# Three stretches reordered on one core: the end of a gate, mirrored transposes, and the tail of attention

### Which function is being tuned?

```python
# end of the first block
gate = jax.nn.sigmoid(rms_norm(h, ple_pre_g[i]) @ w_ple_gate[i])
e = p[i] @ w_ple_proj[i]
h = h + rms_norm(gate * e, ple_post_g[i])
...
# second block, per layer
q, k, v, hy, g = jnp.split(h @ w_in[layer], PROJ_SPLITS, axis=-1)
attn = latent_attention(q, k, v, kc, vc)
hyo = hyena_mix(hy, ...)          # short convolution, product, long convolution by spectra
x_mix = merge_branches(attn, hyo, g, w_o_attn[layer], w_o_hyena[layer], w_out[layer])
# merge_branches:
merged = g_attn * (attn_out @ w_o_attn) + g_hyena * (hyena_out @ w_o_hyena)
return merged @ w_out
```

### What does the change do?

The sum of squares leaves the last gate chunk and follows the first two spectrum tiles. The weight split of gate chunk 2 moves on ScalarE into the last chunk's iteration, after the squares of chunk 2 and ahead of the last sigmoid, and on VectorE behind the last product. In layer 1 the mirrored transposes stand behind input chunk 5, and their copy is issued an iteration later. In both layers Hyena's first output chunk is made in halves of two tiles, each after the transposes of one of the last two attention units; its second chunk waits for the last attended head only ahead of its third tile. The copies of attended heads wait for one head each, and the weight split of the first output chunk moves ahead of the last PT copy on ScalarE and the last attended copy on VectorE. Three semaphores are merged into others.

```diff
 act (gate):
-                if j == 2:
-                    split_w(None, FIRST["ple_gate"] + j + AHEAD)
+                if j == 3:
+                    embedded_squares(2)
+                    split_w(None, FIRST["ple_gate"] + 2 + AHEAD)
                 act.wait_ge(S("pg"), j + 1)
                 act.activation(PG[...], GU[...], ACT.Sigmoid).then_inc(S("pg_sig"), 1)
-                if j:
+                if j in (1, 2):
                     embedded_squares(j - 1)
 act (second block):
-                    if q == 5:
+                    if q == 5 + layer:
                         for g in range(GROUPS[layer]):
                             turned_out(g)
...
                 for u, (grp, h) in enumerate(units):
+                    if layer == 0 and u == len(units) - 2:
+                        late_rows(MAIN + HALVES, MROW1)
                     if u and u + 1 < len(units):
                         exps(u + 1)
+                    if u == len(units) - 1:
+                        split_w(None, FIRST[f"oh{layer}"] + AHEAD)
...
-                if layer == 0:
-                    late_rows(MAIN + HALVES, MROW1)
-                act.wait_ge(S("b_o"), u0 + len(units))
                 for k in range(KT):
+                    act.wait_ge(S("b_o"), u0 + len(units) - NH2 + k + 1)
                     act.activation(A2HI[:, k, 0:nt], QKV[:, k, 0:nt], ACT.Copy).then_inc(S("a2_hi"), 1)
                 for j in range(2):
                     c = FIRST[f"oh{layer}"] + j
-                    split_w(None, c + AHEAD)
+                    if j == 1:
+                        split_w(None, c + AHEAD)
 dve (gate):
-                if j == 2:
-                    split_w(None, c + AHEAD)
+                if j == 3:
+                    embedded(2)
...
-                if j:
+                if j in (1, 2):
                     embedded(j - 1)
             embedded(3)
+            split_w(None, FIRST["ple_gate"] + 2 + AHEAD)
             norm_row(7, 2)
 dve (attention's end):
+                split_w(None, FIRST[f"oh{layer}"] + AHEAD)
                 attended(len(units) - 1)
...
-                for j in range(2):
-                    split_w(None, FIRST[f"oh{layer}"] + j + AHEAD)
+                split_w(None, FIRST[f"oh{layer}"] + 1 + AHEAD)
 pe (gate):
-                    if j == 3:
-                        norm_sums(7, 2, SQ1, range(4))
...
-            norm_sums(7, 2, SQ1, range(4, 6))
             spectrum_tile(0)
-            spectrum_tile(1, range(1))
-            norm_sums(7, 2, SQ1, range(6, KT))
-            spectrum_tile(1, range(1, 2))
+            spectrum_tile(1)
+            norm_sums(7, 2, SQ1)
             spectrum_tile(2, range(1))
             norm_rows(7)
 pe (layer 1, within and behind an input chunk):
-                        if q == 5:
-                            turned(0)
-                        elif q == 6:
+                        if q == 6:
                             forward(0)
...
+                    if layer == 1 and q == 5:
+                        turned(0)
 pe (attention's end):
+                def hyena_tiles(j, ts):
+                    c = FIRST[f"oh{layer}"] + j
+                    for t in ts:
+                        for k in range(HT):
+                            last = product(PS[:, 4 * j + t, 0:nt], *weights(c, t, k, 4 * P), HHI[:, k, 0:nt], HLO[:, k, 0:nt],
+                                           k == 0, k == HT - 1)
+                    return last
...
+                    last_two = u - len(units) + 2
...
+                    if last_two >= 0:
+                        if last_two == 0:
+                            chunk_ready(None, FIRST[f"oh{layer}"])
+                            pe.wait_ge(S("hh_lo"), HT * (layer + 1))
+                            if layer == 0:
+                                pe.wait_ge(S("mod_row"), 2)
+                        last = hyena_tiles(0, (2 * last_two, 2 * last_two + 1))
+                        if last_two == 1:
+                            last.then_inc(S("pe_done"), 1)
                 values(len(units) - 1)
-                for j in range(2):
-                    if j == 0:
-                        pe.wait_ge(S("b_o"), u0 + len(units))
...
+                chunk_ready(None, FIRST[f"oh{layer}"] + 1)
+                hyena_tiles(1, range(2))
+                pe.wait_ge(S("b_o"), u0 + len(units))
+                hyena_tiles(1, range(2, 4)).then_inc(S("pe_done"), 1)
 semaphores: bias_in is counted on bias_out, nsink on hg
```

More of the change, by code:

```diff
@@ L682, in _ @@
                 src = bass.AP(tensor=bias_rows.tensor, offset=8 * b * 384, ap=[[1, P], [384, 8], [1, TX]])
-                pool.dma_start(BIAS[b][:, :, :], src).then_inc(S("bias_in"), 16)
+                pool.dma_start(BIAS[b][:, :, :], src).then_inc(S("bias_out"), 16)
             def tap_weights(layer):
@@ L1384, in embedding_rows @@
                 dve.wait_ge(S("in_bias"), 64)
-                dve.tensor_scalar(SINK[:, 1, :], SINK[:, 0, :], -1.0, None, ALU.mult).then_inc(S("nsink"), 1)
+                dve.tensor_scalar(SINK[:, 1, :], SINK[:, 0, :], -1.0, None, ALU.mult).then_inc(S("hg"), 1)
             def context(part):
@@ L1484, in score_maxima @@
                     dve.wait_ge(S("a_mx"), 2 * g + 2)
-                    dve.wait_ge(S("nsink"), 1)
+                    dve.wait_ge(S("hg"), 1)
                     sinks = over_tiles(SINK[:, 1, 4 * g:4 * g + 4], 2)
@@ L1509, in mixed_lo @@
                                       AHI1[:, 2 * g:2 * g + 2, :].bitcast(F32), ALU.subtract).then_inc(S("act_lo"), 2)
-                dve.wait_ge(S("bias_in"), 32)
+                dve.wait_ge(S("bias_out"), 48)
                 scores_in(0)
@@ L2590, in _ @@
                         values_turned()
-                values(len(units) - 1)
-                for j in range(2):
-                    if j == 0:
-                        pe.wait_ge(S("b_o"), u0 + len(units))
[L2596 to L2600, removed]
+                    if last_two >= 0:
[7 more added lines that the diff above has]
+                            last.then_inc(S("pe_done"), 1)
+                values(len(units) - 1)
+                chunk_ready(None, FIRST[f"oh{layer}"] + 1)
+                hyena_tiles(1, range(2))
+                pe.wait_ge(S("b_o"), u0 + len(units))
+                hyena_tiles(1, range(2, 4)).then_inc(S("pe_done"), 1)
                 def mix(i, m):
```

### What does the profiler show before the change?

One profiled execution on the slowest core, in us unless ns is written; L12 is line 12 of the kernel. 1 busy time (PEld: TensorE's weight loads), 2 busy tenths in 40 slices (PEclk: granted clock), 3 DMA queues, 4 the chain that ended last, 5 costly groups with the idle time before them and its releaser, 6 DMA issues.

```text
span 1892.6 us, 27472 instructions
## 1 busy us (share of the span) xinstructions
PE 1838.1 (97%) x11306; PEld 1562.0 (83%) x11306; DVE 1005.4 (53%) x1198; ACT 798.1 (42%) x1004; POOL 142.8 (8%) x125
## 2 busy tenths in 40 slices
PE   7999999999998999999999999999999999999998
PEld 6779895888996788768888788888887878988898
DVE  5756465587665565553434423223227675566654
ACT  6444445554444533554323422222226445355553
POOL 3000111200003210100000100000001010000000
PEclk9999999999998999999999999999999999999999
DMA  9996477677542422333224233422354422556651
GB/s 284 300 272 225 155 241 274 209 215 201 191 150 68 129 89 67 100 123 108 89 89 115 75 111 89 110 89 95 123 227 151 134 68 90 178 146 188 180 198 67
DMA packets 296030, 284.38 MB, mean 150 GB/s; under 512 B 8853, under 2 KB 273700, under 8 KB 290814
## 3 DMA queue, kind: packets, MB, share of 16 engines
q1 hardware_dynamic: 293802, 278.05, 46.7%
q0 software_dynamic: 1904, 4.89, 0.8%
q10 hardware_dynamic: 227, 0.06, 0.0%
HBM read 280.71 MB, written 2.12 MB: 149 GB/s over the span
## 4 chain that ended last, share of the span: by engine, by line
PE 89%; DVE 4%; ACT 3%; POOL 2%; issue 1%; DMA 1%; ACTq 0%; DVEq 0%; SPq 0%
PE PS L1893 20%; PE PS L1895 19%; PE PS L1894 19%; PE PS L1938 13%; PE PS L1939 6%; PE PS L2496 2%; PE PS L2074 1%; POOL X L695 1%; PE PS L2482 1%; PE PS L2586 1%; POOL SQ L673 1%; ACT WHI L757 1%; PE PS L2089 1%; PE PS L2462 1%; PE PS L2445 1%
## 5 line engine op out<-in xcount | busy, mean ns | idle before, releaser
L1227 DVE TENSOR_TENSOR WLO<-RAW,WHI 128x2048 fp32r<-128x2048 f32 x209 | 484.6, 2320 | 343.6 <-ACT WHI L757 343.3
L757 ACT ACTIVATE WHI<-RAW 128x2048 fp32r<-128x2048 f32 x209 | 398.7, 1909 | 261.1 <-PE PS L1895 241.7
L1893 PE MATMUL PS<-AHL,WHI 128*128 128x512 f32 (+1 forms) x1424 | 490.4, 344 | 4.1 <-DVE AHL L1335 2.0
L1894 PE MATMUL PS<-AHL,WHI 128*128 128x512 f32 (+1 forms) x1424 | 483.0, 339 | 0.0
L1895 PE MATMUL PS<-AHL,WLO 128*128 128x512 f32 (+1 forms) x1424 | 482.9, 339 | 0.0
L1938 PE MATMUL PS<-AHL,WHI 128*128 128x512 f32 x1056 | 379.0, 402 | 4.3 <-DVE AHL L1335 2.4
L1893 PEld LDWEIGHTS PS<-AHL,WHI 128*128 128x128 f32 x1424 | 272.1, 191 | 39.6 <-issue 8.2
L1939 PE MATMUL PS<-AHL,WLO 128*128 128x256 f32 x1056 | 298.1, 282 | 0.0
L1894 PEld LDWEIGHTS PS<-AHL,WHI 128*128 128x128 f32 x1424 | 272.3, 191 | 29.5 <-issue 1.2
L1895 PEld LDWEIGHTS PS<-AHL,WLO 128*128 128x128 f32 x1424 | 272.1, 191 | 29.2
L1938 PEld LDWEIGHTS PS<-AHL,WHI 128*128 128x128 f32 x1056 | 200.6, 190 | 63.1 <-issue 14.4
(11 more groups left out here) (300 smaller groups left out, 1878.6 us busy)
## 6 DMA issues: line engine op xcount, KB each, us to landing
RAW<-in_w_in_dram SPq DMA_DIRECT2D x98, 512.0 KB, 4.5
RAW<-in_ffn_w_gu_dram SPq DMA_DIRECT2D x88, 512.0 KB, 6.4
RAW<-in_w_gate_up_dram SPq DMA_DIRECT2D x88, 512.0 KB, 5.0
MRAW<-in_w_mod_dram SPq DMA_DIRECT2D x32, 1024.0 KB, 7.2
RAW<-in_ffn_w_down_dram SPq DMA_DIRECT2D x44, 512.0 KB, 4.2
RAW<-in_w_down_dram SPq DMA_DIRECT2D x44, 512.0 KB, 4.1
RAW<-in_w_out_dram SPq DMA_DIRECT2D x24, 512.0 KB, 4.5
RAW<-in_w_o_attn_dram SPq DMA_DIRECT2D x16, 512.0 KB, 4.3
```

Of the source, the lines that this page charges most:

```text
L757: act.activation(WHI[:, c % RING, :], RAW[:, c % RING, :], ACT.Copy).then_inc(S("hi_done"), 1)
L1227: dve.tensor_tensor(WLO[:, c % RING, :], RAW[:, c % RING, :], WHI[:, c % RING, :].bitcast(F32), ALU.subtract)\
L1893: pe.matmul(out, whi, xhi, start=first, stop=False, skip_group_check=shared)
L1894: pe.matmul(out, whi, xlo, start=False, stop=False, skip_group_check=shared)
```

### How long did it take before?

| what | value |
|---|---|
| time, median of 3 runs | 1891.81 us (1891.29 to 1893.36) |
| profiled execution, its own time | 1894.35 us |
| its span | 1892.6 us |
| TensorE matmul busy | 1838.1 us (97%) |
| VectorE busy | 1005.4 us (53%) |
| ScalarE busy | 798.1 us (42%) |
| GpSimd busy | 142.8 us (8%) |
| mean granted TensorE clock | 0.989 |

### Faster or slower?

Change in run time: -1.3%.

| | before | after |
|---|---|---|
| median time | 1891.9 us (1891.29 to 1893.36) | 1867.88 us (1866.69 to 1870.94) |
| profiled execution, its own time | 1894.35 us | 1866.69 us |
| its span | 1892.6 us | 1864.9 us |
| TensorE matmul busy | 1838.1 us (97%) | 1823.1 us (98%) |
| mean granted TensorE clock | 0.989 | 0.997 |

The ratio is 0.9874, 95% interval 0.9857 to 0.9892: the change takes about 24 us away (20 to 27). TensorE makes the same 11306 matmuls in both; 15 us of its busy time went. Fewer of them ran at the low clock, which by an estimate can account for most of that: with the mean clocks of the table, (1 - 0.989) x 1892.6 = 20.8 us of full clock were missing before and (1 - 0.997) x 1864.9 = 5.6 us after. How much it did account for was not measured.

What follows compares the result with a forecast made beforehand. TensorE, 97% busy, was taken to bound the kernel. Gate 10.5, transposes 4 and tails 4.5 us sum to 19 us, less 1 us for new waits, giving 1873 us, range 1867 to 1880.

Steps and rivals of the forecast that it cites:

- The gate: End of the last gate chunk: removing the sum that waits for delayed squares starts the normalised branch earlier, 10.5 us, all on the path.
- the slow clock: Behind the gate's stall: chunk's second half took 6.1 us at clock 0.52 instead of about 3, spectrum matmuls ran at 0.77.
- The transposes: Layer 1's mirrored transposes, moved behind a chunk: 2.7 us wait for GpSimd and about 1.4 us of slow clock saved, 4 us.
- The attention tails: Ends of attention, both layers: Hyena tiles fill about 4.0 us of PT waits and 1.0 us for the last head, 4.5 us.
- The allowance of 1 us for new waits: Whole kernel: 1 us taken off the 19 us sum of gains for waits that the change might add.
- The strong other side: Moved splits delay sigmoid, root and last PT copies, about 2 us at four places; removed stalls reappear: about 1896 us; slower, 0.01.
- the merged semaphores: Semaphore merges across the change: claimed that they should cost nothing.

### Why was the prediction right, and where its sizes were off?

The forecast was 1873 us, with 1867 to 1880 as the range; 1867.88 us was measured, at the range's low end. The mechanism was right at all three places: the end of the gate, the mirrored transposes of layer 1, and the attention tails of both layers. The main cause of the gain is the gate: its edit alone took the kernel from 1892.4 to 1877.4 us (ratio 0.9930, 0.9913 to 0.9948), and in the traces 12.1 of the 22.7 us that the edited places give are there. The sizes were too small for the gate (by 1.6 us) and the tails (by 2.0 us), and an allowance of 1 us was not needed. These errors all point the same way and come to 4.6 us, most of the 5.1 us between 1873 and 1867.88 us, which is why the time lies at the edge of the range.

- **The gate, forecast 10.5 us, measured 12.1 us.** The claim was that a sum inside the last chunk held TensorE for squares that a weight split had delayed, that the matmuls behind the stall ran at the low clock, and that all of this lay on the path. All three hold. With the sum taken out but the splits left, the stretch from chunk 2 to the normalised branch shrank from 27.8 to 19.6 us; with the splits moved as well to 15.7 us. With the waits left as they were and TensorE kept busy in them by useless matmuls it was 23.6 us, so in the trace before 4.2 us were the clock's. The remaining 7.9 us are the waits and the order, the sums' own 1.2 us in the queue behind the spectrum matmuls included. The term was too small by 1.6 us: the branch was placed at 600.5 us on the old time axis, where 599.35 follows from the trace after (597.39 plus the 1.96 us that this trace ran ahead), and 10.5 us were counted where 611.5 less 600.5 is 11.
- **The clock's share is not a constant.** With the gate's code of before and only the other edits made, the same stretch took 24.9 us, since the spectrum matmuls ran at 1.00 that time. The gate's gain is 12.1 us against the one trace and 9.2 us against the other. The timed interval (10 to 16.5 us) takes in 12.1 but not 9.2, which is one execution. The kernel of before with both waits filled by useless matmuls was only 1.5 us faster by its times (0.4 slower to 3.4 faster), so the division into 4.2 and 7.9 us is that of the traces and not shown for the average run. The forecast took the slow clock of the one trace before for a fixed part of the gain; that the times bear out a gain of that size is in part luck.
- **The transposes, forecast 4 us, measured 4.1 us.** Of that 2.7 us are the wait for GpSimd, which now passes during the chunk that comes first; GpSimd ends 0.06 us before the transposes begin, so the chunk's 2.9 us of matmuls were just enough. The rest, 1.4 us forecast, hangs on the clock too: in the run with only the gate's sum taken out the wait was still 2.7 us, but the clock behind it stayed at 1.00, and that stretch was 1.3 us shorter than before without any edit there. That the term came out to 0.1 us is in part luck.
- **The attention tails, forecast 4.5 us, measured 2.6 us in layer 0 and 3.9 us in layer 1, 6.5 us.** The waits listed there before were 1.9 us (0.69, 0.69 and 0.52) and 3.1 us (1.46, 1.11 and 0.52). Each tail won 0.7 to 0.8 us more than the waits that the list names. The step that was mis-sized is that listed idle time was taken as all that a stall costs. From the start of one matmul to the start of the next, the three steps with a wait took 0.96, 0.96 and 0.90 us in layer 0 and 1.73, 1.38 and 0.90 us in layer 1, 0.9 us per tail more than the list, which counts only from the end of the matmul before. The value matmuls themselves gave 0.2 us more per tail (in layer 1 the two groups of eight took 1.99 us behind a wait and take 1.89 us now). The new steps between Hyena's and attention's matmuls cost 0.45 and 0.34 us. That adds up to the 2.6 and 3.9 us.
- **The allowance of 1 us for new waits was not needed.** With the splits moved into the tails TensorE has no wait left there. In layer 1 ScalarE's is done at 1555.9 us, and the last PT copy then still waits for its transposes until 1558.2 us. The split on VectorE behind the gate ended at 595.07 us, ahead of the root at 595.29 us.
- **The strong other side, 1896 us by delays from the moved splits in line with sigmoid, root and PT copies, did not come about,** for the reason just given: at the places looked at the engine had more slack than the split needed. Its working does not come out either: four delays of 2 us on 1891.8 us would be about 1900 us.
- **What stays open.** The four places add up to 22.7 us, the median moved by 24.0 us, with 20 to 27 us as interval. The 5 us by which the profiled executions differ elsewhere belong to no edit that the runs could single out: 250 matmul pairs of the last FFN took 86.67 us with the whole change, with the gate's edit alone and with nothing but useless matmuls added to the kernel before, and 88.33 us in the kernel before, with the other edits alone and with only the gate's sum taken out. The transposes and the two tails were run together only, so their shares are read from the traces. That the merged semaphores cost or give anything was not tried by itself.

### What carries over to other kernels?

A wait that TensorE takes in the middle of a dense stretch can be dearer than its own length: look at the steps from start to start and at the granted clock of the stretch behind it, and fill the wait with work that is ready. Real work won 12 us at the gate here; useless matmuls in the same waits won 1.5 us by their times, 3.4 us at most, and too many of them nothing that the times show. Where a reduction only needs to be ready later, take it out of the dense stretch, and then move what delays its inputs; taking it out alone brought 8.2 of 12.1 us here. Price a stretch from more than one execution where the clock changes in it, since the same code gave 24.9 and 27.8 us here.

### What did the runs show of the hardware that was not expected?

- A wait of TensorE of 2.1 us was followed by a slow stretch in one execution and not in another, with the same code at the gate. Behind it the six spectrum matmuls took 4.54 us in the trace before and 2.84 us (at a granted clock of 1.00) in the kernel with only the other edits made. They also took 4.54 us (granted clock 0.62 over that stretch) where useless matmuls had cut the 5.1 us wait ahead to 0.38 us. The Trainium skill, page "TensorE: Matmul & The Clock Gate", section "What's actually happening", says of the rise of the clock that it is run-variable: the number of matmuls that run at the lower clock first differs between runs of the same kernel. The traces agree in kind, here for the fall of the clock, with the 4.54 and 2.84 us just named.
- The same happened behind the 2.7 us wait for GpSimd in layer 1, its code the same in both kernels: the clock was 0.74 in the 5.6 us behind it before, and 1.00 in the kernel with only the gate's sum taken out:

```profile
1466.90:1472.50 5.60, 5.55 (x40) 5.25 (x41) 2.63 (x2) 2.57 (x4) 0.00 (x0) 1.00 0.80 267
```

- No long wait need have come before it: before, TensorE was busy for all of 298 to 305 us, a stretch that the change does not touch, at a granted clock of 0.56, and the like stretch after ran at 1.00. The last wait listed ahead of it was 0.81 us in both:

```profile
298.00:305.00 7.00, 7.00 (x32) 2.33 (x31) 5.54 (x10) 4.71 (x22) 1.29 (x1) 0.56 0.42 140
```

```profile
296.00:303.00 7.00, 6.88 (x46) 4.22 (x47) 5.69 (x13) 5.08 (x22) 0.79 (x1) 1.00 0.47 163
```

- At a granted clock of 1.00 the pairs of matmuls over 512 and 256 columns in the last FFN came every 0.353 us in some executions and every 0.347 us in others (88.33 and 86.67 us over 250 pairs), with unchanged code. No run here shows why.
